# First stage of a hybrid encoder layer: where the latent norm is applied, which engine scales V and K, and how the conv units are dealt out to the slots

### What is the reference?

```python
def rms_norm(x, g):
    y = xf * lax.rsqrt(jnp.mean(xf * xf, axis=-1, keepdims=True) + EPS)
    return (y * g.astype(jnp.float32)).astype(x.dtype)
def mla_attention(c_q, c_kv, k_pe, cos, sin, q_a_norm_g, w_uq, kv_a_norm_g, w_ukv, q_norm_g, k_norm_g):
    q = (rms_norm(c_q, q_a_norm_g) @ w_uq).reshape(b, s, ATTN_HEADS, QK_HEAD_DIM)
    kv = (rms_norm(c_kv, kv_a_norm_g) @ w_ukv).reshape(b, s, ATTN_HEADS, QK_NOPE_DIM + V_HEAD_DIM)
    k_nope, v = jnp.split(kv, [QK_NOPE_DIM], axis=-1)
    k = jnp.concatenate([k_nope, k_pe_h], axis=-1)
    q = rms_norm(q, q_norm_g); k = rms_norm(k, k_norm_g)
    ...  # rotary on the last 32, then dense softmax attention
def hybrid_layer(...):
    proj = rms_norm(x, ln_mix_g) @ w_in
    c_q, c_kv, k_pe, z, xbc, dt_raw = jnp.split(proj, split_idx, axis=-1)
    attn = rms_norm(mla_attention(...), attn_out_norm_g)
    ssm = mamba2_mixer(z, xbc, ...)   # silu(conv5(xbc)), two SSD scans, gate silu(z), norm
    x = x + jnp.concatenate([attn, ssm], axis=-1) @ w_out
    x = x + jnp.square(jax.nn.relu(rms_norm(x, ln_mlp_g) @ w_mlp_up)) @ w_mlp_down
```

### Which lines change?

The latents go into the Q, K, V projections unnormalised: ScalarE copies them (cn), and their mean squares enter the later norms. With m the mean square of a latent, Q's norm adds EPS * (m + EPS) to its own mean square; K's norm likewise with the rotary part weighted by Ak = m + EPS; V is scaled by the latent's inverse root, now on ScalarE (`A.mul`), after the chain. K's column weight gqk moves from VectorE to ScalarE too. The X and C units are dealt out by a table of two or three a slot, from slot 5, and the last slot is 19 instead of 20. The ring of h tiles has 12 instead of 8, the ring xst 3 instead of 4, the latent copy cT one buffer instead of two; qr lies in the memory of dskipI. The weights of z are loaded after those of the latents have landed, those of x, B, C after the first kd copy, and the conv diagonals and the scaled wX are made in slots 2 and 4 instead of 1 and 2.

```diff
-            xst = [sba(f"xst{i}", [128, 512], BF16) for i in range(4)]
+            xst = [sba(f"xst{i}", [128, 512], BF16) for i in range(3)]
...
-            hT2 = sba("hT2", [128, 8, 1024], BF16)
+            hT2 = sba("hT2", [128, 8, 1536], BF16)
...
-            cT = [sba(f"cT{i}", [128, 3, 128], BF16) for i in range(2)]
+            vl = [sba(f"vl{i}", [128, 3]) for i in range(2)]
+            eA, Ak, Bk = sba("eA", [128, 1]), [sba(f"Ak{i}", [128, 1]) for i in range(2)], sba("Bk", [128, 1])
+            ssq = sba("ssq", [128, 8])
+            cT = sba("cT", [128, 3, 128], BF16)
...
-            qr = [sba(f"qr{i}", [128, 8, 32]) for i in range(2)]
+            qr = [dskipI[:, 4 * i:4 * i + 4, :].bitcast(F32).rearrange("p a (b d) -> p (a b) d", d=32) for i in range(2)]
...
-            LAST = NT + 4
...
+            LAST = NT + 3
...
-            def xi(s, odd):
-                n = 2 * (s - 4) + odd
-                return n if 0 <= n < 32 else None
-
-            def ci(s, odd):
-                n = 2 * (s - 4) if not odd else 2 * (s - 5) + 1
-                return n if 0 <= n < 32 else None
+            NX = {5: 2, 6: 2, 7: 2, 8: 3, 9: 3, 10: 2, 11: 2, 12: 2, 13: 2, 14: 2, 15: 2, 16: 3, 17: 3, 18: 2}
+
+            def xl(s):
+                n0 = sum(NX.get(r, 0) for r in range(s))
+                return list(range(n0, n0 + NX.get(s, 0)))
+
+            def cl(s):
+                return xl(s - 1)
 
             banks = {}
             order_ = []
             for s_ in range(LAST + 1):
-                for kind, i_ in (("X", xi(s_, 0)), ("C", ci(s_, 1)), ("Z", zi(s_)), ("C", ci(s_, 0)), ("X", xi(s_, 1))):
-                    if i_ is not None:
-                        banks[kind, i_] = len(order_)
-                        order_.append((kind, i_))
+                units = [("X", i_) for i_ in xl(s_)[:1]] + [("C", i_) for i_ in cl(s_)[:1]] + [("Z", zi(s_))] * (zi(s_) is not None)
+                units += [("C", i_) for i_ in cl(s_)[1:]] + [("X", i_) for i_ in xl(s_)[1:]]
+                for u_ in units:
+                    banks[u_] = len(order_)
+                    order_.append(u_)
...
-                for dc in range(8):
-                    G.dma_start(out=wz[:, dc, :], in_=w_in_d[dc * 128:(dc + 1) * 128, 416:928]).then_inc(d_wz, 16)
-                for dc in range(8):
-                    G.dma_start(out=wX[:, dc, :], in_=w_in_d[dc * 128:(dc + 1) * 128, 928:1952]).then_inc(d_wX, 16)
...
-                    for n in (ci(s - 1, 1), ci(s - 1, 0)):
+                    for n in cl(s - 1):
...
-                            Y.dma_start(out=xsc[cc * 128:(cc + 1) * 128, g * 512 - 2 + lo:g * 512 + 510], in_=xst[n % 4][:, lo:512]).then_inc(d_xs[n % 4], 16)
+                            Y.dma_start(out=xsc[cc * 128:(cc + 1) * 128, g * 512 - 2 + lo:g * 512 + 510], in_=xst[n % 3][:, lo:512]).then_inc(d_xs[n % 3], 16)
...
-                        T.wait_ge(v_cn, t + 1)
+                        T.wait_ge(a_cn, t + 1)
...
-                            T.wait_ge(v_Kn, t)
...
+                        if t > 0:
+                            T.wait_ge(v_Kn, t)
...
-                            T.wait_ge(v_cn, s)
+                            T.wait_ge(a_cn, s)
...
-                    if n >= 4:
-                        A.wait_ge(d_xs[n % 4], 16 * (n // 4))
-                    A.activation(xst[n % 4][:], bank("C", n)[:], AF.Silu, bias=pcol[:, C_CONVB + cc:C_CONVB + cc + 1]).then_inc(a_c, 1)
+                    if n >= 3:
+                        A.wait_ge(d_xs[n % 3], 16 * (n // 3))
+                    A.activation(xst[n % 3][:], bank("C", n)[:], AF.Silu, bias=pcol[:, C_CONVB + cc:C_CONVB + cc + 1]).then_inc(a_c, 1)
...
-                        A.wait_ge(p_V, t + 1)
-                        A.copy(Vt[:, t, :, 0:64], psV[:].rearrange("p (h d) -> p h d", d=64)).then_inc(a_V, 1)
                     if 0 <= s < NT:
                         A.wait_ge(p_L, s + 1)
-                        A.activation(scrl[:, 0:256], psL[:, 0:256], AF.Square, scale=256 ** -0.5, accum_out=vb[s % 2][:, 1:2])
-                        A.activation(scrl[:, 256:384], psL[:, 256:384], AF.Square, scale=128 ** -0.5, accum_out=vb[s % 2][:, 2:3])
-                        A.activation(scrl[:, 384:416], psL[:, 384:416], AF.Square, scale=96 ** -0.5, accum_out=kpsb[:, s:s + 1]).then_inc(a_ls, 1)
+                        if s >= 2:
+                            A.wait_ge(v_Bk, s - 1)
+                            A.wait_ge(v_h, s + 2)
+                            A.wait_ge(p_cT, s - 1)
+                        A.activation(scrl[:, 0:256], psL[:, 0:256], AF.Square, scale=256 ** -0.5, accum_out=vl[s % 2][:, 0:1])
+                        A.activation(scrl[:, 256:384], psL[:, 256:384], AF.Square, scale=128 ** -0.5, accum_out=vb[(s + 1) % 2][:, 1:2])
+                        A.activation(scrl[:, 384:416], psL[:, 384:416], AF.Square, scale=96 ** -0.5, accum_out=vl[s % 2][:, 2:3]).then_inc(a_ls, 1)
+                        A.copy(cn[s % 2][:], psL[:, 0:384]).then_inc(a_cn, 1)
                     if s < 0:
                         continue
...
+                    t = s - 1
+                    if 0 <= t < NT:
+                        A.wait_ge(p_V, t + 1)
+                        A.wait_ge(v_r, t + 4)
+                        A.mul(Vt[:, t, :, 0:64], psV[:].rearrange("p (h d) -> p h d", d=64), rb[s % 2][:, 1:2]).then_inc(a_V, 1)
+                    t = s - 4
+                    if 0 <= t < NT:
+                        A.wait_ge(d_KT[t % 2], 16 * (t // 2 + 1))
+                        A.wait_ge(v_gqk, 1)
+                        A.mul(KT[0:64, :, tk(t)], KT[0:64, :, tk(t)], gqk[0:64, :]).then_inc(a_KT, 1)
                 A.wait_ge(p_F, 1)
...
+                        if t > 0:
+                            V.wait_ge(p_V, t)
+                        V.tensor_copy(cT[:].rearrange("p c k -> p (c k)"), psCT).then_inc(v_cT, 1)
...
+                        V.wait_ge(a_ls, t + 1)
+                        V.tensor_scalar(eA[:], vl[t % 2][:, 0:1], EPS, EPS * EPS - EPS, ALU.mult, ALU.add)
+                        if t >= 2:
+                            V.wait_ge(g_Kr, t - 1)
+                        v_then(V.tensor_scalar(Ak[t % 2][:], vb[s % 2][:, 1:2], EPS, None, ALU.add))
+                        V.scalar_tensor_tensor(Bk[:], vl[t % 2][:, 2:3], EPS, Ak[t % 2][:], ALU.add, ALU.mult).then_inc(v_Bk, 1)
                         V.wait_ge(a_sq, t + 1)
-                        V.tensor_reduce(vb[s % 2][:, 3:11], scrq[:].rearrange("p (h d) -> p h d", d=96), AX.X, ALU.add).then_inc(v_redq, 1)
+                        V.tensor_reduce(ssq[:], scrq[:].rearrange("p (h d) -> p h d", d=96), AX.X, ALU.add).then_inc(v_redq, 1)
                         V.wait_ge(a_sk, t + 1)
-                        V.tensor_reduce(ssk[t % 2][:], scrk[:].rearrange("p (h d) -> p h d", d=64), AX.X, ALU.add).then_inc(v_redk, 1)
+                        V.tensor_reduce(ssk[:], scrk[:].rearrange("p (h d) -> p h d", d=64), AX.X, ALU.add).then_inc(v_redk, 1)
+                        V.wait_ge(v_redq, t + 1)
+                        V.tensor_scalar(vb[s % 2][:, 2:10], ssq[:], eA[:], None, ALU.add)
                         V.wait_ge(v_redk, t + 1)
-                        V.wait_ge(a_ls, t + 1)
-                        v_then(V.tensor_scalar(vb[s % 2][:, 11:19], ssk[t % 2][:], kpsb[:, t:t + 1], None, ALU.add))
-                    if 0 <= s < NT:
-                        V.wait_ge(p_L, s + 1)
-                        V.wait_ge(a_ls, s + 1)
-                        V.tensor_copy(kd[:, s, :], psL[:, 384:432]).then_inc(v_kd, 1)
+                        V.wait_ge(v_Bk, t + 1)
+                        v_then(V.tensor_scalar(vb[s % 2][:, 10:18], ssk[:], Bk[:], EPS, ALU.add, ALU.subtract))
                     if s <= NT:
                         if s + 2 < NT:
                             V.wait_ge(a_xs, s + 3)
...
+                            V.wait_ge(a_V, s - 2)
...
-                    if 0 <= s < NT:
-                        V.tensor_scalar(cn[s % 2][:, 0:256], psL[:, 0:256], rb[s % 2][:, 1:2], None, ALU.mult)
-                        V.tensor_scalar(cn[s % 2][:, 256:384], psL[:, 256:384], rb[s % 2][:, 2:3], None, ALU.mult).then_inc(v_cn, 1)
-                    t = s + 2
-                    if t < NT:
-                        V.tensor_scalar(xn[t % 2][:], xin[t % 2][:], rb[s % 2][:, 0:1], None, ALU.mult).then_inc(v_xn, 1)
...
+                    if 0 <= s < NT:
+                        V.wait_ge(a_cn, s + 1)
+                        if s >= 4:
+                            V.wait_ge(g_Kr, s - 3)
+                        V.tensor_copy(kd[:, s % 4, :], psL[:, 384:432]).then_inc(v_kd, 1)
+                    t = s + 2
+                    if t < NT:
+                        V.tensor_scalar(xn[t % 2][:], xin[t % 2][:], rb[s % 2][:, 0:1], None, ALU.mult).then_inc(v_xn, 1)
+                    for n in xl(s)[1:]:
                         raw_evac(n)
...
-                    if s == 1:
+                    if s == 2:
...
```

(90 more changed lines are left out.)

### Where does the old version spend its time?

How to read it: one execution, slowest core, us unless ns; L and a number is a source line. 1 busy time by engine, 2 the same in 40 slices (tenths; PEclk the granted TensorE clock), 3 DMA queues, 4 the chain that set the end, 5 groups by cost and what they waited for, 6 DMA issues and landing times.

```text
span 1115.8 us, 21329 instructions; the slowest of 8 cores (1106.9 to 1115.8 us)
## 1 busy us (share of the span) xinstructions
PE 940.5 (84%) x6522; PEld 476.2 (43%) x6522; DVE 669.3 (60%) x1216; ACT 503.3 (45%) x779; POOL 469.1 (42%) x583
## 2 busy tenths in 40 slices
PE   0448988886877786677778799999999999999998
PEld 0124444433544454454454344444444444444443
DVE  5667777761478899998986353707070707070707
ACT  1335555434988788788895464030303030303030
POOL 8143333422486677686771014050505060605050
PEclk9969999997999898998999899999999999999999
DMA  9635765464812331732448633422222222222007
GB/s 157 132 63 101 140 110 105 80 90 75 193 41 69 93 96 53 147 82 63 115 89 135 160 115 38 77 38 39 38 38 38 38 38 38 38 39 39 1 9 294
DMA packets 105230, 93.35 MB, mean 84 GB/s; under 512 B 69280, under 2 KB 88096, under 8 KB 105120
## 3 DMA queue, kind: packets, MB, share of 16 engines
q1 hardware_dynamic: 86608, 68.42, 26.1%
q0 software_dynamic: 18512, 23.56, 14.6%
HBM read 84.98 MB, written 14.81 MB: 89 GB/s over the span
## 4 chain that ended last, share of the span: by engine, by line
PE 53%; DVE 21%; issue 11%; ACT 5%; SPq 3%; DMA 3%; POOL 2%; DVEq 1%; ACTq 0%; POOLq 0%
PE p_ps_o L1293 20%; PE p_ps_u L1166 11%; PE p_ps_t L1166 9%; ACT s_PT L931 3%; PE p_ps_l L755 3%; DVE s_zu L999 2%; PE p_ps_o L1206 2%; PE p_ps_o L1208 2%; DVE s_zu L992 2%; PE p_psQ L364 1%; PE p_ps_o L767 1%; SPq L744 1%; DVE s_state L984 1%; PE p_psL L379 1%; ACT s_scrq L433 1%
## 5 line engine op out<-in xcount | busy, mean ns | idle before, releaser
L1307 DVE TENSOR_TENSOR s_x<-s_x,p_ps_o 128x512 f32<-128x512 f32 x256 | 175.9, 688 | 248.5 <-PE p_ps_o L1293 248.1
L931 ACT ACTIVATE s_PT<-p_ps_l 128x1024 bf16<-128x1024 f32 x256 | 249.1, 1020 | 22.7 <-PE p_ps_l L755 19.3
L1293 PE MATMUL p_ps_o<-s_wdn,s_actT 128*128 128x512 bf16 x1024 | 222.3, 379 | 0.0
L755 PE MATMUL p_ps_l<-s_QT,s_KT 96*128 96x512 bf16 x512 | 166.0, 408 | 62.0 <-ACT s_PT L931 52.8
L1180 POOL TENSOR_TENSOR s_actT<-s_rl 128x512 bf16<-128x512 bf16 x128 | 133.0, 1039 | 193.8 <-ACT s_rl L1173 189.2
L1173 ACT ACTIVATE s_rl<-p_ps_u 128x512 bf16<-128x512 f32 x72 | 42.8, 595 | 265.5 <-PE p_ps_u L1166 262.8
L1293 PEld LDWEIGHTS p_ps_o<-s_wdn,s_actT 128*128 128x128 bf16 x1024 | 100.3, 98 | 120.7
L767 PEld LDWEIGHTS p_ps_o<-s_Vt,s_PT 128*128 128x128 bf16 x2048 | 103.4, 102 | 70.9 <-issue 18.1
L1166 PE MATMUL p_ps_u<-s_hT,s_wup 128*128 128x512 bf16 x576 | 130.7, 379 | 0.0
L767 PE MATMUL p_ps_o<-s_Vt,s_PT 128*128 128x65 bf16 x2048 | 110.9, 199 | 0.7 <-ACT s_PT L931 0.7
L1166 PE MATMUL p_ps_t<-s_hT,s_wup 128*128 128x512 bf16 x448 | 101.3, 379 | 0.0
(11 more groups left out here) (191 smaller groups left out, 1411.7 us busy)
## 6 DMA issues: line engine op xcount, KB each, us to landing
s_accb<-accd SPq DMA_DIRECT2D x32, 512.0 KB, 4.5
s_xin<-x SPq DMA_DIRECT2D x16, 512.0 KB, 4.2
s_xt<-x SPq DMA_DIRECT2D x16, 512.0 KB, 3.6
s_wup<-w_up POOLq DMA_DIRECT2D x8, 1024.0 KB, 10.8
s_wdn<-w_dn POOLq DMA_DIRECT2D x8, 1024.0 KB, 9.7
out<-s_x SPq DMA_DIRECT2D x16, 512.0 KB, 2.7
xsc<-s_xst SPq DMA_DIRECT2D x24, 128.0 KB, 5.0
s_wX<-w_in POOLq DMA_DIRECT2D x8, 256.0 KB, 22.2
```

The costliest lines, as they stand in the source:

```text
L755: ins = T.matmul(ps_l[step % NPL][:, b * 512:(b + 1) * 512], lhsT=KT[0:96, h, tk(2 * kp + b)], rhs=QT[0:96, h, qsl(qc)], start=True, stop= ...
L931: A.activation(PT[i % NPT][:], ps_l[i % NPL][:], AF.Exp, scale=96 ** -0.5).then_inc(a_E, 1)
L1293: ins = T.matmul(psD[n % 4], lhsT=actT[:, fc, tk(t)], rhs=wdn[sl][:, fc, cs], start=fc == 0, stop=fc == 3)
L1307: V.tensor_tensor(x1[:, t, cs], x1[:, t, cs], psD[n % 4], ALU.add).then_inc(v_acc, 1)
```

### How long did it take before?

| | |
|---|---|
| time, median of 3 | 1114.02 us |
| profiled execution | 1116.94 us, span 1115.8 us (slowest core) |
| PE, DVE, ACT, POOL busy | 84%, 60%, 45%, 42% of the span |
| chain that ended last | PE 53%, DVE 21%, issue 11%, ACT 5% |
| stage 1, 175 to 200 us | PE 21.68, DVE 18.87, ACT 13.81, POOL 8.84 us busy of 25 |

### What happened to the run time?

New time over old: 0.9877, so faster.

The kernel with the change takes 1100.7 us (median of 4 runs, 1100.04 to 1101.26) against 1114.08 us: a ratio of 0.9877 (95% interval 0.986 to 0.9894), 13.4 us faster. The profiled execution took 1100.04 us; its slowest core has a span of 1098.9 us.

A forecast was written before the change was run, and what follows sets the result against it. The prediction took stage 1's slots to be bound by a loop through in-order VectorE, not by an engine. Its terms, 13 - 5 + 7 + 2 - 3 = 14 us gained, gave 1100 us, range 1091 to 1110.

The forecast's parts named there:

- the sum: Stage 1 forecast gain: 13 - 5 + 7 + 2 - 3 = 14 us.
- A slot is bound by a loop, not by an engine: Stage 1: loop through VectorE sets the 12.1 us slot; shedding 1.2 us gives 10.9, just above TensorE's 10.5.
- Eleven slots in the middle give 13 us: Stage 1 after the opening: VectorE sheds 1.2 us in each of eleven slots, 13 us gained.
- some 5 us go back: Stage 1's eleven slots: two units of x, B, C more, three-unit slots bound by TensorE; about 5 us lost.
- 7 us from four slots: Opening, 41.48 to 100.30 us: also without the wait for latent squares, about 1.8 us a slot saved, 7 us.
- 2 from the loads: Opening: x and latent weights no longer load beside wX, bringing 2 us more.
- The tail: End of stage 1: one slot fewer, but three output tiles against a 5.95 us store; about 3 us lost.
- The strongest rival: Ring's stores hold convolutions 2.5 us in 14 slots, 35 us against 17 gained: 1132 us; slower overall given 0.07.
- ScalarE's idle time holds its new work: Stage 1: ScalarE takes on some 2 us a slot, expected to fit in its idle time.
- Later stages should not move: After stage 1, the first quarter of the span: no change expected.

### Why was the prediction right in its total, and which of its steps were not?

The forecast was 1100 us (1091 to 1110), and 1100.7 us was measured. Stage 1, the projections, goes in slots, one per tile of 128 tokens; a unit is one piece of the x, B, C projection, 128 channels by 512 tokens, with its convolution. The main cause is the one the prediction named: each slot was a loop through VectorE, and the change took work of that engine out of it. With the unnormalised latents and the moves to ScalarE alone the kernel took 1093.4 us, 20.7 us less than before, and the step from one query projection to the next fell from 12.1 to 11.08 us; with the new schedule alone it took 1117.6 us, 0.36% more (0.24 to 0.47%), with a step of 12.30 us. The outcome is the first less a price of about 7 us for the schedule (1100.7 against 1093.4). If the opening's four slots are counted to the arithmetic, the sum had 20 us for the arithmetic (13 and 7) and -6 for the schedule (-5, +2 and -3), so both came within 1.5 us; the terms inside them fit less well.

- *A slot is bound by a loop, not by an engine, and comes to 10.9 us without the removed work.* Right: 11.08 us measured with the arithmetic alone. Moving K's weight of 787 ns off VectorE in the old kernel, and nothing else, gave 11.45 us a slot and 1105.6 us in all; putting it back beside the new arithmetic cost 5.7 us. The latents and V account for the rest, about 12 to 15 us of 20.7. Whether that is the work taken off VectorE, or that the latents no longer wait for the inverse roots, no run separates.
- *Eleven slots in the middle give 13 us; those with three units are bound by TensorE, and some 5 us go back.* The net of 8 us is right for the median core, 7.9 us (133.3 to 125.4), by two terms that were both too large: with the arithmetic alone the eleven slots gave 11.6 us (133.3 to 121.7), and the new schedule took 3.7 of them back. A slot of three units took 13.4 us, all of it TensorE's chain, where the same slot with two took 11.6. The core that ended last gained only 5.5 us, since there stores of conv results, which the chain of waits shows, held two slots: they took 12.2 and 13.5 us, where six of the other cores took 10.8 to 11.5 and 11.8 to 12.6.
- *The opening: 7 us from four slots and 2 from the loads.* The total fits (5.0 + 4.5 = 9.5 on the slowest cores), its parts do not. With the arithmetic alone the four slots did give 7 us (58.1 to 59.2 us before, 51.4 to 52.1 after), and the first projection came 3.2 us earlier as a mean over the cores, with the old order of loads; the prediction had nothing for that. In the full change the first projection came 5.0 us earlier, but the four slots gave only 4.5 us, since VectorE scaled wX, the weights of the units, in the last of them; TensorE waited 5.3 us for it and ran the first unit at half clock. With the old load order the kernel took 1098.3 us, not more than with the new one, so the 2 us that the prediction put down to the loads don't exist in the total.
- *The tail, from the last projection on, loses 3 us to a ring of three output tiles.* It lost 3.3 us on the slowest core and 1.4 us on the median one. With four tiles ScalarE's waits for stores fell from 9.3 to 2.2 us and the kernel took 1098.2 us; but part of that waiting was in the middle, not only in the tail. The strongest rival, that the ring holds the convolutions by 2.5 us in each of 14 slots and the kernel takes 1132 us, did not come: the slowest core had four such waits, the longest 3.2 us. The ring and the loads put back one at a time gave 2.5 and 2.4 us of the schedule's 7; dealing out the units anew was not run by itself.
- *ScalarE's idle time holds its new work.* Nearly. It was busy 17.18 us of 25, and TensorE came to wait for V's scaling, which now stands at the end of ScalarE's slot: 11.7 us in 6 waits. It is the transpose of the next latents that waits; before, it waited 14.8 us in 5 waits for VectorE to scale them.
- *Later stages should not move.* They moved a little, by less than the two profiles show. From the end of stage 1 the slowest core needed 845.8 us instead of 851.0. Attention, from its first exponential to its last, has the same length in both on average over the cores (319 us); the saving is in the output projection, where VectorE waits for the first tile of x. The slowest core of the kernel before, then of the kernel after:

```profile
DVE s_x L1255 <- DMA s_xt<-x: 9.0, 1, 9.0
```

```profile
DVE s_x L1273 <- DMA s_xt<-x: 4.3, 1, 4.3
```

Over all cores that wait was 6.4 to 9.0 us before and 2.6 to 4.4 us after. With four output tiles, though, it was 7.5 us on the slowest core, and with the slower schedule alone the same stage was as short as with the change, so it isn't tied to the gain of stage 1. What sets it was not tried; it makes 2 to 5 us of a total uncertain. The profiled execution before was also a long one: its cores took 1111.8 us in the mean, against 1108.8 in eleven others, so about 3 of the 5 us may be that execution's alone.

The good agreement of 1100 with 1100.7 us is in part luck. The sum put all of its 14 us into stage 1, and as means over the eight cores stage 1 did give 14.2 us (264.1 to 249.9). But over eleven executions before and four after the mean of the cores fell by 15.9 us (1108.8 to 1092.9), so about 1.7 us came from behind stage 1, by an estimate from these means. And the time is that of the slowest core, whose lead over the mean of the cores grew by 2.2 us, from 4.4 to 6.6. These two nearly cancel, and the sum had neither.

### What carries over to other kernels?

Where the slot is longer than its busiest engine is busy, follow the loop from one occurrence of an operation to the next, and count what the in-order engine on it can shed; that gave the size here within 0.2 us a slot. Then stop: here, with the slot near TensorE's limit, dealing out the units anew had nothing left to win, and a third unit made a full slot 1.8 us longer. When a change bundles arithmetic and schedule, measure both halves: here one was worth 20.7 us and the other cost 4 us alone and 7 beside the first. And read a stage on all cores: the slowest one alone showed 5.5 us where the median core gained 7.9.

### What did the runs show of the hardware?

VectorE's scaling of x got slower though it is the same operation: it now falls together with a rotary product of GpSimd, which got slower too. Timelines of the kernel before and of the kernel after, then the groups by form of the kernel with the arithmetic alone:

```profile
182.50 0.73 POOL L603 TENSOR_TENSOR s_qtmp<-s_qr,s_tq 128x256 f32<-128x256 f32 x1 [1.89 <-DVE s_Qtm L552]
182.75 0.51 DVE L485 COPY s_raw<-s_raw 128x4 bf16<-128x4 bf16 x1
```

```profile
183.54 0.92 DVE L572 TENSOR_SCALAR s_xn<-s_xin,s_rb 128x1024 bf16<-128x1024 f32 x1
...
183.86 1.19 POOL L622 TENSOR_TENSOR s_qtmp<-s_dskipI,s_tq 128x256 f32<-128x256 f32 x1
...
184.38 0.70 DVE L493 COPY s_raw<-s_raw 128x4 bf16<-128x4 bf16 x1
```

```profile
L630 POOL TENSOR_TENSOR s_qtmp<-s_dskipI,s_tq 128x256 f32<-128x256 f32 x10 | 11.4, 1137 | 0.0
L586 DVE TENSOR_SCALAR s_xn<-s_xin,s_rb 128x1024 bf16<-128x1024 f32 x9 | 8.6, 952 | 0.0
```

Before, the two took 744 and 733 ns. A copy of four elements a partition ends together with GpSimd's product in both kernels: it takes 0.70 us behind it now and took 0.51 us before, where the second copy of a slot takes 0.16 and 0.15. So about 0.4 us of what VectorE shed came back in each slot, 0.2 in the scaling of x and 0.2 in the copy; an estimate from these rows. The Trainium skill, SBUF — State Buffer, section "Who interferes with whom", says that VectorE and GpSimd share a pair of ports, and that beside a VectorE instruction in a mode that takes both of its pairs, whichever engine issued first holds the shared one for its whole instruction while the other waits. The lengthened pairs and the copy that ends with the product (at 185.08 and 185.05 us) agree with that. Which operand takes the port no run here separates.

TensorE's clock was lower in the thinner opening. With no units in slot 4 and a wait of 5.3 us for wX, TensorE was busy 16.47 us between 75 and 100 us and the granted clock was 0.78, a mix of the two levels; the first unit after the wait took 3.57 us, at a granted clock of 0.50 between 85 and 91 us. With the old load order, again without units in slot 4 but without that wait, the clock of the stretch was 0.86. With units in that slot (the arithmetic alone) TensorE was busy 22.73 us, the clock was 1.00, and such a unit takes 1.73 us. The Trainium skill, TensorE: Matmul & The Clock Gate, section "Part 1: The HAM clock gate", says that how busy TensorE has been lately decides between the two levels, and these rows agree.
